# A tile's front begun six steps ahead of its period, with a wider selection and a new order of the sample tile's loads

**Profiler page.** One profiled execution on the slowest core, in us unless ns is written; L12 is line 12 of the kernel. 1 busy time (PEld: TensorE's weight loads), 2 busy tenths in 40 slices (PEclk: granted clock), 3 DMA queues, 4 the chain that ended last, 5 costly groups with the idle time before them and its releaser, 6 DMA issues.

```text
span 3417.0 us, 31486 instructions
## 1 busy us (share of the span) xinstructions
PE 2956.4 (87%) x8213; PEld 1387.0 (41%) x8213; DVE 2108.0 (62%) x4852; ACT 1529.9 (45%) x4155; POOL 2078.7 (61%) x2162
## 2 busy tenths in 40 slices
PE   8788999879997899889997899789968997689976
PEld 6744444334443444334443343234423442244221
DVE  2345655856576656856575667766685668354594
ACT  2313653356424653356434653465336633352333
POOL 2003665666656666666666766676777767465675
PEclk9999999999999999999999999899999999798989
DMA  8307999999999999999999999999999999899998
GB/s 311 135 24 290 389 362 347 375 394 387 378 336 375 400 382 359 376 397 387 378 363 361 409 410 391 363 410 408 395 362 409 409 396 353 319 365 350 356 354 346
DMA packets 358876, 1222.63 MB, mean 358 GB/s; under 512 B 42747, under 2 KB 65244, under 8 KB 357404
## 3 DMA queue, kind: packets, MB, share of 16 engines
q0 software_dynamic: 308288, 1121.46, 85.5%
q1 hardware_dynamic: 22540, 66.55, 5.1%
q10 hardware_dynamic: 27872, 32.61, 2.9%
HBM read 1195.69 MB, written 25.79 MB: 357 GB/s over the span
## 4 chain that ended last, share of the span: by engine, by line
PE 47%; DMA 18%; DVE 15%; issue 7%; POOL 6%; ACT 5%; SPq 0%; ACTq 0%; DVEq 0%; POOLq 0%
PE ps L1091 24%; DMA rows<-in_peer_v,idx 13%; PE ps L973 7%; PE ps L857 5%; DMA rows<-in_peer_u,idx 5%; DVE rows L1497 5%; PE ps L956 4%; POOL rows L479 3%; POOL rows L469 3%; PE ps L810 2%; DVE r L1378 1%; DVE r L1343 1%; DVE r L1338 1%; DVE r L1379 1%; DVE r L1382 1%
## 5 line engine op out<-in xcount | busy, mean ns | idle before, releaser
L1091 PE MATMUL ps<-rows,diag 128*128 128x512 f32 (+1 forms) x4224 | 2050.5, 620 | 361.0 <-DMA rows<-in_peer_v,idx 188.0
L1497 DVE CUSTOM_DVE_ANT_0 rows<-rows,ps 128x1024 f32<-128x1024 f32 x1056 | 1263.4, 1216 | 698.9 <-DMA rows<-in_peer_u,idx 695.7
L479 POOL DMA_INDIRECT rows<-in_peer_v,idx x1056 | 1029.3, 975 | 727.3 <-PE ps L1091 540.9
L1091 PEld LDWEIGHTS ps<-rows,diag 128*128 128x128 f32 (+1 forms) x4224 | 776.0, 194 | 1484.4 <-issue 1160.5
L469 POOL DMA_INDIRECT rows<-in_peer_u,idx x1056 | 1024.2, 970 | 504.2 <-issue 278.7
L747 ACT ACTIVATE act_g<-act_g 128x1 f32<-128x1 f32 x1056 | 211.2, 200 | 1115.6 <-DVE act_g L1497 1097.2
L753 ACT ACTIVATE diag<-ident,act_g 128x128 f32<-128x128 f32 x1024 | 411.2, 402 | 390.0 <-PE ps L1091 363.5
L749 ACT ACTIVATE act_g<-act_g,gate 128x1 f32<-128x1 f32 x1056 | 311.0, 295 | 34.3
L973 PE MATMUL ps<-w_sc,r 128*128 128x512 f32 (+1 forms) x576 | 282.3, 599 | 1.2 <-ACT r L663 1.2
L857 PE MATMUL ps<-rows 128*128 128x416 f32 (+1 forms) x704 | 242.2, 499 | 0.0
L857 PEld LDWEIGHTS ps<-rows 128*128 128x128 f32 x704 | 133.1, 190 | 105.2 <-issue 64.4
(11 more groups left out here) (269 smaller groups left out, 1823.6 us busy)
## 6 DMA issues: line engine op xcount, KB each, us to landing
rows<-in_w_in ACTq DMA_DIRECT2D x42, 512.0 KB, 5.0
rows<-in_peer_u,idx POOLq DMA_INDIRECT x1056, 7.4
rows<-in_peer_v,idx POOLq DMA_INDIRECT x1056, 7.3
r<-proj SPq DMA_DIRECT2D x7, 1344.0 KB, 10.3
proj<-staged ACTq DMA_DIRECT2D x44, 192.0 KB, 4.2
w_sc<-in_w_q_t SPq DMA_DIRECT2D x8, 1024.0 KB, 8.4
rows<-in_w_in POOLq DMA_DIRECT2D x14, 512.0 KB, 5.6
w_o<-in_w_in POOLq DMA_DIRECT2D x10, 512.0 KB, 7.1
```

The lines of the kernel that those rows point to most:

```text
L479: nc.gpsimd.indirect_dma_start(ring[:, slot, :], None, a["peer_v"], bass.IndirectOffsetOnAxis(ap=idx[g % 2][:, k:k + 1], axis=0), engine_s ...
L1091: last = nc.tensor.matmul(Y[j][0:m, :], diag[:, n % DIAGS, 0:m], ring[:, slot, 512 * j:512 * (j + 1)], start=(k == 0), stop=(k == steps_of ...
L1497: V.tensor_tensor_reduce(ring[:, slot, :], ring[:, slot, :], hn_u, 1.0, 0.0, ALU.mult, ALU.add, col).then_inc(S["dots"], 1)
```

**Starting point.**

| what | before |
| --- | --- |
| median time | 3413.99 us |
| profiled execution | 3418.86 us |
| its span | 3417.0 us |
| busy: PE, DVE, ACT, POOL | 2956.4, 2108.0, 1529.9, 2078.7 us |
| mean HBM rate | 358 GB/s |
| software queue's share of 16 DMA engines | 85.5% |

**Task.**

```python
# front of a token tile
proj = rmsnorm(x) @ w_in                       # 22 chunks of 128 columns
attn = sliding-window attention (8 heads, 2 kv heads, window 128, sinks, relative bias)
o_h  = hgrn2(proj)                             # recurrent state, 4 heads of 128 x 128
h    = x + concat(attn, o_h) @ w_o
hn   = rmsnorm(h)
qry  = (hn @ w_q).reshape(8 heads, 2, 128)
sc   = einsum('thcd,hcnd->thcn', qry, keys)    # 8 x 2 x 128 scores per token
sv, si = top_k(sc, 16)
cand = sv[:, :, 0, :, None] + sv[:, :, 1, None, :]
fv, fi = top_k(cand.reshape(8, 256), 16)       # 128 experts per token
eidx = take_along_axis(cidx, fi);  gate = softmax(fv)
# rows of a token tile: 128 picks per token
ue, ve = u[eidx], v[eidx]                      # two gathered rows of 1024 per pick and token
act  = gelu(einsum('thkd,td->thk', ue, hn))
y    = rmsnorm(h + einsum('thk,thkd->td', gate * act, ve))
```

**Modification.** The front of tile p+1 starts at step 122 of period p-1 (for the first tile, six steps are put ahead of period -1) and all of its steps fall six earlier. `BLOCK_AT` and `FOLD_AT` move with it, and a few blocks are spaced anew. The second stage of the selection has three steps instead of two for each pair of heads, and its one-hot part is split over single steps, so that the indices come at front step 119 instead of 115, which is step 113 of the period. On SyncE the next tile's last projection chunk is loaded before the wait for `hn_taken`. For the sample tile the large projection load, the mask and the one-hot are issued first, only the key chunk and one store stay behind `k7_kept`, the caches are loaded during the period before, and the two DRAM-to-DRAM cache copies go ahead of all periods.

```diff
+AHEAD = 6
+BLOCK_AT = {-1: [90 + 2 * b for b in range(10)],
+            0: [23, 26, 29, 32, 35, 38, 41, 80, 86, 92, 98, 104],
+            1: [25, 31, 37, 81, 89, 97, 105, 113],
+            2: [25, 31, 37, 82, 93, 104, 115],
+            3: [25, 31, 37, 80, 88, 96, 104]}
+FOLD_AT = [4 * c - 1 for c in range(2 * PH)]
...
+def steps(p):
+    return range(-AHEAD if p < 0 else 0, PICKS)
+def front_at(p, k):
+    step, tile = (k + AHEAD) % PICKS, p + 1 + (k + AHEAD) // PICKS
+    return (step, tile) if tile <= TILES else None
+def time_of(step, f):
+    return (f - 1, step - AHEAD) if step >= AHEAD or f == 0 else (f - 2, step - AHEAD + PICKS)
...
-        s_oh = hn[:, 264:396]
+        s_oh = r3[:, 0:132]
...
                 if not is_sample(f):
                     if f:
                         sp.dma_start(pj, proj[f, :, 0:CHUNKS - 1, :]).then_inc(S["proj_in"], 16)
+                        sp.wait_ge(S["kv_shifted"], f + 1)
+                        sp.dma_start(k_t[:, 1, :], proj[f, :, CHUNKS - 1, :]).then_inc(S["proj_in"], 16)
...
+                    if f:
                         sp.wait_ge(S["hn_taken"], f)
                     sp.dma_start(hn[:, :], a["norm_ffn"]).then_inc(S["w_ffn_in"], 16)
-                    if f:
-                        sp.wait_ge(S["kv_shifted"], f + 1)
-                        sp.dma_start(k_t[:, 1, :], proj[f, :, CHUNKS - 1, :]).then_inc(S["proj_in"], 16)

             def load_sample(f):
+                sp.dma_start(spj, proj_s[:, 0:CHUNKS - 1, :]).then_inc(S["proj_in"], 16)
+                sp.dma_start(s_mask, a["s_mask"]).then_inc(S["caches_in"], 16)
+                sp.dma_start(s_oh, a["s_onehot"]).then_inc(S["caches_in"], 16)
                 sp.dma_start(a["v_win_prompt"], v_n[:, 1, :]).then_inc(S["out_kv"], 16)
                 sp.dma_start(a["state_prompt"], state[:, :, :]).then_inc(S["out_kv"], 16)
+            def load_sample_k(f):
                 sp.wait_ge(S["k7_kept"], 1)
+                sp.dma_start(k_t[:, 1, 0:NS], proj_s[:, CHUNKS - 1, :]).then_inc(S["proj_in"], 16)
                 sp.dma_start(a["k_win_prompt"], r3[:, 896:1024]).then_inc(S["out_kv"], 16)
-                for out_name, in_name in (("k_win_sample", "cache_k"), ("v_win_sample", "cache_v")):
-                    sp.dma_start(a[out_name][:, 0:WINDOW - DEC_T, :], a[in_name][:, DEC_T:WINDOW, :])\
-                      .then_inc(S["out_kv"], 16)
+            def load_caches():
                 sp.dma_start(kc_t.rearrange("p (b j) -> p b j", b=DEC_B), a["cache_k_t"].rearrange("b p j -> p b j"))\
                   .then_inc(S["caches_in"], 16)
                 sp.dma_start(vc, a["cache_v"].rearrange("b j x -> j b x")).then_inc(S["caches_in"], 16)
-                sp.dma_start(s_mask, a["s_mask"]).then_inc(S["caches_in"], 16)
-                sp.wait_ge(S["hn_taken"], TILES)
-                sp.dma_start(s_oh, a["s_onehot"]).then_inc(S["caches_in"], 16)
-                sp.dma_start(k_t[:, 1, 0:NS], proj_s[:, CHUNKS - 1, :]).then_inc(S["proj_in"], 16)
-                sp.dma_start(spj, proj_s[:, 0:CHUNKS - 1, :]).then_inc(S["proj_in"], 16)
...
+            for out_name, in_name in (("k_win_sample", "cache_k"), ("v_win_sample", "cache_v")):
+                sp.dma_start(a[out_name][:, 0:WINDOW - DEC_T, :], a[in_name][:, DEC_T:WINDOW, :])\
+                  .then_inc(S["cache_out"], 16)
             for p in periods:
                 w, g, f = parts(p)
                 if f is not None:
                     load_front(f)
-                    finish(w)
                     if is_sample(f):
                         load_sample(f)
+                        load_sample_k(f)
+                    finish(w)
...
                     sp.wait_ge(S["h_ready"], f + 1)
+                    if f == TILES - 1:
+                        load_caches()
...
             # the same in the loops of ScalarE, TensorE and VectorE
-                for k in range(PICKS):
+                for k in steps(p):
...
-                    if f is not None:
-                        front(k, f)
+                    if front_at(p, k):
+                        front(*front_at(p, k))
...
             # VectorE, selection (ScalarE's exponential moves from q == 129 to 132)
                 for j in range(4):
-                    if q == 118 + 2 * j:
+                    if q == 118 + 3 * j:
                         top16(...)
-                if q == 126:
+                if q == 129:
...
                 for j in range(2):
-                    if q == 128 + 2 * j:
-                        oh = onehot[0:n]
+                    oh = onehot[0:n]
+                    if q == 130 + 3 * j:
                         settle()
                         mark(V.tensor_tensor(oh, ..., ALU.is_equal))
+                    if q == 131 + 3 * j:
                         settle()
...
                         mark(V.tensor_tensor(oh4, oh4, ..., ALU.mult))
+                    if q == 132 + 3 * j:
                         settle()
                         mark(V.tensor_reduce(pos[j][0:n], oh, AX.X, ALU.add))
-                if q == 133:
+                if q == 137:
...
             # VectorE, sample front
-                if k == 2:
+                if k == AHEAD:
                     for g in range(KV):
                         V.tensor_tensor(s_tab[...])
```

More of the change, by code:

```diff
@@ L72 @@
 LATER = 2 * CHUNKS
-BLOCK_AT = {-1: [96 + 2 * b for b in range(10)],
[4 rows of a table removed]
-FOLD_AT = [5 + 4 * c for c in range(2 * PH)]
+AHEAD = 6
+BLOCK_AT = {-1: [90 + 2 * b for b in range(10)],
[4 rows of a table added]
+FOLD_AT = [4 * c - 1 for c in range(2 * PH)]
 SKEW = 3 * P
@@ L228, in build @@
             dots diag_ready vsum own_dve own_act rows_written
-            caches_in out_kv k7_turned k7_kept set_up lb_shifted lb_exp s_turned s_tab_ready s_bias_mm s_bias_kept
+            caches_in cache_out out_kv k7_turned k7_kept set_up lb_shifted lb_exp s_turned s_tab_ready s_bias_mm s_bias_kept
             st_in0 st_in1 st_in2 st_out0 st_out1 st_out2 kdm_ready st_mm st_new ot_kept ot_turned o_kept""".split()
@@ L370, in load_front @@
                     sp.wait_ge(S["proj_out"], stores_before(CHUNKS))
-                    sp.wait_ge(S["block"], CHUNKS)
-                    sp.wait_ge(S["parked"], 16)
-                    sp.dma_start(xn_3, xn_dram).then_inc(S["xn_in"], 16)
                 if f == 5:
@@ L378, in load_front @@
                         sp.dma_start(pj, proj[f, :, 0:CHUNKS - 1, :]).then_inc(S["proj_in"], 16)
+                        sp.wait_ge(S["kv_shifted"], f + 1)
+                        sp.dma_start(k_t[:, 1, :], proj[f, :, CHUNKS - 1, :]).then_inc(S["proj_in"], 16)
+                    if f == 2:
+                        sp.wait_ge(S["block"], CHUNKS)
+                        sp.wait_ge(S["parked"], 16)
+                        sp.dma_start(xn_3, xn_dram).then_inc(S["xn_in"], 16)
+                    if f:
                         sp.wait_ge(S["hn_taken"], f)
                     sp.dma_start(hn[:, :], a["norm_ffn"]).then_inc(S["w_ffn_in"], 16)
-                    if f:
-                        sp.wait_ge(S["kv_shifted"], f + 1)
-                        sp.dma_start(k_t[:, 1, :], proj[f, :, CHUNKS - 1, :]).then_inc(S["proj_in"], 16)
             def load_sample(f):
+                sp.dma_start(spj, proj_s[:, 0:CHUNKS - 1, :]).then_inc(S["proj_in"], 16)
+                sp.dma_start(s_mask, a["s_mask"]).then_inc(S["caches_in"], 16)
+                sp.dma_start(s_oh, a["s_onehot"]).then_inc(S["caches_in"], 16)
                 sp.dma_start(a["v_win_prompt"], v_n[:, 1, :]).then_inc(S["out_kv"], 16)
                 sp.dma_start(a["state_prompt"], state[:, :, :]).then_inc(S["out_kv"], 16)
+            def load_sample_k(f):
                 sp.wait_ge(S["k7_kept"], 1)
+                sp.dma_start(k_t[:, 1, 0:NS], proj_s[:, CHUNKS - 1, :]).then_inc(S["proj_in"], 16)
                 sp.dma_start(a["k_win_prompt"], r3[:, 896:1024]).then_inc(S["out_kv"], 16)
-                for out_name, in_name in (("k_win_sample", "cache_k"), ("v_win_sample", "cache_v")):
-                    sp.dma_start(a[out_name][:, 0:WINDOW - DEC_T, :], a[in_name][:, DEC_T:WINDOW, :])\
-                      .then_inc(S["out_kv"], 16)
+            def load_caches():
                 sp.dma_start(kc_t.rearrange("p (b j) -> p b j", b=DEC_B), a["cache_k_t"].rearrange("b p j -> p b j"))\
@@ L454, in _ @@
             sp.wait_ge(S["y_out"], 16 * (TILES + 1))
-            sp.wait_ge(S["out_kv"], 16 * (3 + 2 + 2 * DEC_B))
+            sp.wait_ge(S["out_kv"], 16 * (3 + 2 * DEC_B))
+            sp.wait_ge(S["cache_out"], 32)
         @block.gpsimd
@@ L670, in front @@
                                              ACT.Copy).then_inc(S["sc_kept"], 1)
-                if q == 129:
+                if q == 132:
                     act.wait_ge(S["gate_d"], f + 1)
@@ L680, in sample_front @@
                     nc.scalar.activation(r3[:, 896:1024], F[3][:, 0:P], ACT.Copy).then_inc(S["k7_kept"], 1)
```

(17 more changed lines are left out.)

**Effect.** Run time stayed within half a per cent, down by 0.26%.

| what | before | after |
| --- | --- | --- |
| median time | 3415.47 us (20 runs) | 3409.86 us (20 runs) |
| ratio to before | 1 | 0.9974, 95% interval 0.9964 to 0.9984 |
| profiled execution | 3418.86 us | 3400.69 us |
| its span | 3417.0 us | 3398.8 us |
| first `hn_u` copy, last prompt `hn_u` copy | 289.2, 2904.5 us | 292.6, 2908.8 us |

The kernel is 0.26% quicker by the ratio, some 9 us (5.6 us by the plain medians), where some 39 us were forecast.

What follows compares the result with a forecast made beforehand. The prediction held the row stage bound in turn by PE (end of scoring), DVE (selection) and transfers near 394 GB/s. 3414 - 28 (selection) - 16 (sample tile) = 3370 us, stated as 3375 since gains may wait for transfers; range 3342 to 3408.

Steps and rivals of the forecast that it cites:

- At 349 GB/s the window loses 4.6 us, so 3 to 4 us for each of eight periods: Selection, DVE busy 37.12 of 40 us: wider spacing recovers transfer time lost against 394 GB/s, about 28 us in all.
- The shift only slides a front against the period, I give it nothing: Fronts six steps earlier: removes no PE work and leaves the scoring stretch as it is, so 0 us.
- the forecast's strongest way to a slower time: Period boundaries: next front's transposes hold PE's in-order queue some 6 us for eight of them, giving 3446 us; slower, chance 0.09.
- 16 us from the sample tile: Sample tile: PE's 26.2 us wait for projections falls to about 10 us as the large load goes out before the boundary.
- Moved cache copies cost nothing: DRAM-to-DRAM cache copies moved ahead of all periods fall into a stretch of little traffic, so 0 us.

Runs made afterwards that it cites:

- the second trace of the change: Trace from the changed kernel run again, unaltered, on another chip beside two further variants; that run measured 3407.94 us, ratio 0.9975 to the kernel before.

**Why the prediction missed: the selection was priced several times too high, and the shift was not free.**

The changed kernel took 0.9974 of the time before (interval 0.9964 to 0.9984), 3409.86 against 3415.47 us. Forecast were 3375 us and a range of 3342 to 3408. The time ended just above that range and within half a per cent of the time before, a case that had been given a chance of 0.20.

**The main cause.** Two parts save time and a third gives most of it back. With only the new order of the sample tile's loads the kernel took 0.9952 of before (0.9937 to 0.9967), 16.9 us less. Shift and new block spacing (with each tile's key chunk loaded earlier), put on top of those loads, raised that to 1.0010 (0.9996 to 1.0024), 20.9 us more. The wider selection then brought it down to the change's 0.9974, some 12 us less. Seen from the other side, the change without its shift and block spacing took 0.9923 (0.9899 to 0.9946), some 17 us less than with them. So the selection gave 12 us where 28 were forecast, shift and block spacing cost 17 to 21 us where nothing was forecast, and these two misses of 16 and 17 to 21 us account for the 35 us between 3375 and 3409.86 us.

**"At 349 GB/s the window loses 4.6 us, so 3 to 4 us for each of eight periods."** This step failed: forecast 28 us, measured 3 to 4 with the wider selection alone (0.9992, 0.9980 to 1.0004, which can't be told from zero) and some 12 in the changed kernel. A dip in the rate of one window was taken for lost time without a look at the windows behind it. In the kernel before, the selection does put DVE behind: in 20 us windows of period 5 it dots 5, 6 and 6 rows. But gathered rows wait in their slots meanwhile, and in the next window DVE dots 10. With the wider spacing the counts are 4, 9, 6 and 8. Both sum to 27 rows at the same time of the trace. Rows 104 to 119 of that period take 42.1 us with the old spacing and 41.6 with the wide one, and the undisturbed stretch earlier in the period would take 41.0 (20.5 us for eight rows, while 410 GB/s flow), so the slots had made that burst good within 16 rows. Over the span PE's wait for the diagonal fell by 45.7 us and its wait for v rows rose by 47.1 us, of which some 13 us are one wait at the start that changed its name.

What the spacing did give in the changed kernel, the forecast did not have. Of the 16.5 us between the trace with the old selection and the second trace of the change, 6.6 are there when the 25th row is dotted: with the old selection the indices come 5 to 7 us earlier, the gathers start while ScalarE still waits for the store of a projection block (12.0 us), the next tile's key chunk is loaded at 303.5 instead of 296.0 us (first trace of the change), and PE waits 15.3 us for it instead of 9.0, ahead of the first row. Periods 1 to 6 have 5.4 us of the rest, about 1 us each and not 3 to 4. Without the shift the wider spacing costs at the same place: it puts ScalarE's gate exponential behind the last projection block, VectorE waits 14.2 us for it instead of 8.6, and the first indices come 5.0 us later.

**"The shift only slides a front against the period, I give it nothing."** This step failed as well, by the times above, though not in the steady state: periods 4 to 6 together take 1054 to 1060 us in the traces with the shift and 1051 to 1058 in those without. A boundary does suffer from it: the first six steps of periods 5 and 6 take 19.3 to 19.4 us instead of 15.2 to 15.4, since ScalarE spends 6.4 us on the new front between the first two diagonals. But the following six steps take 14.6 to 14.9 us instead of 16.6 to 18.2, as the same burst used to stand there. When the burst was put ahead of the boundary, the kernel became no quicker (0.9998 against 0.9975 for the change on the same chip): periods 1 to 6 stayed as they were, and the kernel's 25th row came 7 to 9 us later. So the forecast's strongest way to a slower time, a hold of 6 us at each boundary, is a real hold of about 4 us, of which 2 to 3 are given back within six steps. It comes from ScalarE's burst and not from PE's transposes, which the forecast had named; those hold PE once, at the start.

**What was left out of the sum.** The new spacing of the projection blocks was in the diff and got no term. With the old spacing, shifted by six, the kernel took 0.9960 (0.9946 to 0.9974) beside the change's 0.9975, 6.7 us less by the medians. These intervals overlap, but the traces have it in the one period whose late blocks had been moved together: it takes 384.4 to 386.1 us in four traces with the new spacing and 377.7 to 383.3 in five with the old. So this is likely rather than shown. What the shift costs by itself is then 0.9960 against 0.9923, some 13 us, and just as uncertain. In the traces period 0, the one with the rows of the first tile, takes 405 to 406 us in the change and 400.3 without the shift. It is not the early transposes: in the change PE waits 9.0 us for their key chunk ahead of the first row, but before the change it waited 12.6 us for the first diagonal at that place, and the first sum of a row starts at 308.3 us in both. The first 24 rows take 63 us with and without the shift, so this loss comes behind them. The old block spacing did not shorten period 0 either (405.6 us), so this part has no cause yet.

**"16 us from the sample tile."** Right in mechanism and size. Forecast was a rest of about 10 us of wait behind the small load; it is 8.5 us with this part alone and 7.1 us in the change, and the part alone gained 16.9 us. The shift adds some 6 us in the last period and behind it: from the last prompt copy to the end there are 490.0 us in the change and 496.5 with the loads alone.

**"Moved cache copies cost nothing."** Held as far as the start shows it: the first indices come at 288.7 us with and without them.

**What stays open.** The loss by shift and block spacing is shown by times, and what is said of its places rests on single traces (the one without the shift is 9.7 us above the median of its kernel). A kernel with much less selection work on DVE was not tried, so what a real cut of that work would bring is not known; shown is only that its spacing brings 3 to 12 us and not 28.

**What to carry to other kernels.**

A dip in a rate is lost time only if the windows behind it don't show the catch-up. Count finished units (here rows) at a mark after the burst, in both kernels, and price only what is still missing there. Where a ring of buffers already hides a burst, spreading it mostly moves waiting from one releaser to another; what pays is the one long wait in which nothing else can run, here 26 us for a load queued behind others that nobody needed yet. Every part of a diff gets its own term, also the small constants at its edge. And a part is measured both alone and in the company it will have: the wider selection was worth 3 to 4 us by itself and some 12 beside the shift.

**What the runs showed of the hardware.**

A change of ScalarE's function between two activations cost 1.29 us here: the activation before ends at 2563.58 and the next begins at 2564.87, with a table load of 1.28 us between. The Trainium skill, in "ScalarE: Activation LUTs", section "What ACT_TABLE_LOAD costs", states 1283 ns for the load and about 2.66 us together with a drain. The trace agrees with the first figure; the drain does not show as time between these instructions, and the measured 1.29 us decides.

All transfers together reached 409 to 412 GB/s in their best windows at a DMA share of 1.02 to 1.03, and in 20 us in which VectorE was busy for 19.83 they fell to 293 GB/s at a share of 0.85: the share fell by a sixth where the rate fell by over a quarter, so the two do not fall in step.
